# Output gate applied to every expert's rows in the last layer of a hybrid trunk, and its closing sums reordered

**Profile.** The page is one execution under the profiler, slowest core; times in us unless marked ns, Lnnn a source line. Parts: engine busy times, 40 slices in busy tenths (PEclk is TensorE's granted clock), DMA queues, the critical chain, the costliest instruction groups (busy, mean ns, idle before and its releaser), DMA issues.

```text
span 1315.9 us, 17739 instructions
## 1 busy us (share of the span) xinstructions
PE 1161.7 (88%) x7360; PEld 653.9 (50%) x7360; DVE 403.9 (31%) x759; ACT 219.7 (17%) x417; POOL 136.1 (10%) x118
## 2 busy tenths in 40 slices
PE   4899998999999389999999189998999579999875
PEld 1444444767644245654564055554865355645442
DVE  0131123794322741212111423034832531111004
ACT  2120221112220411110010222131121210111101
POOL 0002011550000010000000200211400010000001
PEclk9799999989999779999999689999999879999998
DMA  9222114652370478999997541137517469999995
GB/s 380 108 109 78 65 64 172 245 191 80 134 299 9 184 281 339 399 425 422 427 424 268 165 169 64 64 128 261 218 65 320 160 268 374 411 426 426 428 427 216
DMA packets 34481, 318.87 MB, mean 242 GB/s; under 512 B 6497, under 2 KB 7649, under 8 KB 16737
## 3 DMA queue, kind: packets, MB, share of 16 engines
q1 hardware_dynamic: 22432, 292.03, 55.3%
q10 hardware_dynamic: 7072, 13.11, 2.8%
q0 software_dynamic: 4896, 12.59, 2.7%
HBM read 308.79 MB, written 14.16 MB: 245 GB/s over the span
## 4 chain that ended last, share of the span: by engine, by line
PE 77%; DMA 11%; DVE 7%; ACT 2%; issue 2%; SPq 0%; POOL 0%; DVEq 0%; ACTq 0%; POOLq 0%
PE ps L843 14%; PE ps L1185 12%; PE ps L1087 6%; PE ps L830 6%; PE ps L1217 6%; PE ps L1188 4%; DMA ring<-in_w_mod 3%; DMA arena<-in_w_down 3%; PE ps L776 3%; PE ps L1191 2%; PE ps L1000 2%; DMA arena<-in_w_gate 2%; PE ps L1226 2%; PE ps L1162 2%; PE ps L1016 2%
## 5 line engine op out<-in xcount | busy, mean ns | idle before, releaser
L843 PE MATMUL ps<-ring,featT 128*128 128x512 f32 (+1 forms) x480 | 186.9, 550 | 0.0
L843 PEld LDWEIGHTS ps<-ring,featT 128*128 128x128 f32 x480 | 90.7, 190 | 92.3 <-issue 89.9
L1185 PE MATMUL ps<-arena 128*64 128x256 f32 x896 | 104.5, 387 | 5.9 <-ACT arena L1512 2.4
L2055 DVE TENSOR_TENSOR arena<-arena,ps 128x256 f32<-128x256 f32 (+2 forms) x32 | 15.6, 488 | 254.5 <-PE ps L1185 132.1
L1185 PEld LDWEIGHTS ps<-arena 128*64 128x64 f32 x896 | 64.7, 139 | 43.4 <-issue 15.8
L830 PE MATMUL ps<-featT,ring 128*128 128x512 f32 (+1 forms) x192 | 82.5, 588 | 2.3 <-ACT featT L1337 2.3
L1087 PE MATMUL ps<-ring,featT 128*128 128x512 f32 x192 | 82.7, 592 | 0.0
L2069 DVE COPY arena<-ps 128x512 f32<-128x512 f32 (+2 forms) x30 | 25.0, 834 | 142.2 <-PE ps L1217 65.5
L2314 POOL DMA_INDIRECT arena<-ffn_rows,slot_i x22 | 24.1, 1094 | 412.0 <-DVE slot_i L2047 412.0
L1519 ACT ACTIVATE arena<-ps 128x256 f32<-128x256 f32 (+2 forms) x32 | 14.0, 437 | 308.6 <-PE ps L1185 144.4
L1188 PE MATMUL ps<-arena 128*128 128x512 f32 x128 | 59.5, 622 | 2.3 <-ACT arena L1512 2.3
(11 more groups left out here) (314 smaller groups left out, 1611.2 us busy)
## 6 DMA issues: line engine op xcount, KB each, us to landing
ring<-in_w_mod SPq DMA_DIRECT2D x21, 2048.0 KB, 8.2
arena<-in_w_up SPq DMA_DIRECT2D x20, 2048.0 KB, 16.7
arena<-in_w_gate SPq DMA_DIRECT2D x16, 2048.0 KB, 16.8
ring<-in_w_down SPq DMA_DIRECT2D x12, 2048.0 KB, 13.3
arena<-in_w_down SPq DMA_DIRECT2D x12, 2048.0 KB, 17.7
ring<-in_w_in SPq DMA_DIRECT2D x10, 2048.0 KB, 7.9
ring<-in_w_gate SPq DMA_DIRECT2D x8, 2048.0 KB, 18.9
ring<-in_w_out SPq DMA_DIRECT2D x4, 2048.0 KB, 8.3
```

The costliest lines, as they stand in the source:

```text
L843: o = mm(bank[:, lo:hi], featT[:, k, P * i:P * i + P], W[:, k, lo:hi], start=k == 0, stop=k == KD - 1)
L1185: o = mm(ps[64 * half:64 * half + 64, m, 0:256], X_[:, k, at:at + SMALL_CAP], W[:, k, 256 * half:256 * half + 256], start=k == 0, stop=k = ...
```

**Timings so far.**

| | before |
|---|---|
| time, median of 3 (range) | 1318.07 us (1317.95 to 1320.23) |
| the profiled execution's own time | 1317.74 us |
| its span, first to last instruction | 1315.9 us |
| busy: PE / DVE / ACT / POOL | 88% / 31% / 17% / 10% |
| DVE copies out of PSUM, L2069 (both layers) | x30, 834 ns mean |

**Task.**

```python
for layer in range(DEPTH):                       # DEPTH = 2
    ...                                          # token mixing, residual
    f_l = modulate(rmsnorm(h_lat, norm_ffn[layer]), sh_f, sc_f)
    h_lat = h_lat + g_f * moe_ffn(f_l, router_w, router_b, w_gate[layer], w_up[layer], w_down[layer])
...
def moe_ffn(...):                                # gates: two of 16 experts per token
    for e in range(N_EXPERTS):
        he = jax.nn.silu(t @ w_gate[e]) * (t @ w_up[e])
        out = out + gates[:, e:e + 1] * (he @ w_down[e])
```

**Patch.** In layer 1 every expert's rows are multiplied by the output gate on the way out of PSUM: two operations on 64 partitions instead of one copy, and four more on 32 partitions for a middle expert. The gathered blocks then need only their routing weights: each is added to `h` by one operation on VectorE, and ScalarE's scaling and the later multiplication by the gate drop out. Tile 0's gathered sum stands after expert 14's rows, tile 1's after expert 15's rows.

```diff
@@ ScalarE, experts
-                    for i in range(T):
+                    for i in range(0 if plan.joined else T):
                         t = t0 + i
                         act.wait_ge(S(f"back{2 * i % 4}"), backs(l, 2 * i, first, n_round))
-                        from_ = back_joined[2 * i] if plan.joined else back[2 * i % 4]
-                        A(from_ if plan.joined else tokA[:, t, :], from_, ACT.Identity, scale=gate2[:, 1, t:t + 1]).then_inc(S("half_act"), 1)
+                        A(tokA[:, t, :], back[2 * i % 4], ACT.Identity, scale=gate2[:, 1, t:t + 1]).then_inc(S("half_act"), 1)
@@ VectorE, result(r, q)
-                    if q in plan.joined:
+                    if plan.joined:
+                        bank = 4 if q == NE - 1 else 3
                         for half in range(2):
                             s = slice(64 * half, 64 * half + 64)
-                            o = V.tensor_tensor(Yb[s, q % 2, 0:512], ps[s, 3 + q % 2, :], grow[s, 1, 512 * half:512 * half + 512], ALU.mult)
+                            o = V.tensor_tensor(Yb[s, q % 2, 0:512], ps[s, bank, :], grow[s, 1, 512 * half:512 * half + 512], ALU.mult)
+                        for g in range(4 if plan.middle(q) else 0):
+                            s = slice(32 * g, 32 * g + 32)
+                            o = V.tensor_tensor(Yb[s, q % 2, 512:768], ps[s, 4, 0:256], grow[s, 1, 256 * g:256 * g + 256], ALU.mult)
                         o.then_inc(S("y_dve"), 1)
                         return
@@ VectorE, add_gathered(i)
                     t, q = t0 + i, 2 * i + 1
-                    sum_ = back_joined[2 * i]
-                    dve.wait_ge(S(f"back{q % 4}"), backs(l, q, first, n_round))
-                    dve.wait_ge(S("half_act"), ended(l, first, n_round, i + 1))
-                    V.scalar_tensor_tensor(sum_, back_joined[q], gate2[:, 0, t:t + 1], sum_, ALU.mult, ALU.add
-                                           ).then_inc(S("both_dve"), 1)
-                    dve.wait_ge(S("both_dve"), ended(l, first, n_round, i + 1))
-                    V.tensor_tensor(sum_, sum_, grow[:, t // 2, :], ALU.mult).then_inc(S("gated_dve"), 1)
-                    dve.wait_ge(S("gated_dve"), first * NT + n_round * 2 * T + (2 * i + 1))
-                    V.tensor_tensor(h[:, t, :], h[:, t, :], sum_, ALU.add).then_inc(S("gated_dve"), 1)
+                    for n in range(2):
+                        if n == 1:
+                            dve.wait_ge(S("both_dve"), ended(l, first, n_round, i + 1))
+                        dve.wait_ge(S(f"back{(q - 1 + n) % 4}"), backs(l, q - 1 + n, first, n_round))
+                        V.scalar_tensor_tensor(h[:, t, :], back_joined[q - 1 + n], gate2[:, 1 - n, t:t + 1], h[:, t, :], ALU.mult, ALU.add
+                                               ).then_inc(S(("both_dve", "gated_dve")[n]), 1)
@@ VectorE, add_joined(i)
-                    dve.wait_ge(S("gated_dve"), first * NT + n_round * 2 * T + (2 * i + 2))
+                    dve.wait_ge(S("gated_dve"), ended(l, first, n_round, i + 1))
                     dve.wait_ge(S("join_pe"), n_round * 3 + (i + 2))
@@ VectorE, the order at the end
                         product(r, q)
                         if plan.opens(q) and u + 2 < len(units):
                             who(r, u + 2)
-                        if plan.joined and q == NE - 1:
-                            add_gathered(0)
                         if q > 0:
                             result(r, q - 1)
                         if plan.joined and q == 3:
                             weigh_slots(r)
                     if plan.joined:
-                        add_gathered(1)
+                        add_gathered(0)
                     result(r, NE - 1)
                     if plan.joined:
+                        add_gathered(1)
                         for i in range(T):
                             add_joined(i)
```

**Predicted.** Weight transfers set the last expert stage's pace, with a serial VectorE tail behind them; tile 1's last sum would end between 1305.8 and 1306.4 against 1312.83, saving 6.4 to 7.0 us: 1311.3 us, range 1309.3 to 1313.4.

**Outcome.** About level: a run takes 0.37% less time than it did.

| | before | after |
|---|---|---|
| time, median (range) of 19 runs each | 1318.07 us (1312.81 to 1323.91) | 1313.84 us (1305.72 to 1318.26) |
| ratio to before | | 0.9963 (95% interval 0.9945 to 0.9980) |
| span of the profiled execution | 1315.9 us | 1312.0 us |
| its own time | 1317.74 us | 1313.84 us |

The ratio is a gain of 4.9 us, between 2.6 and 7.2. Single runs of one kernel scatter over some 11 to 13 us, more than the change moves, so the mechanism is read from stretches of the traces.

The account below looks back on a forecast made before the run.

Parts of the forecast that it names:

- the gathers land 0.7 us later: Last expert stage: expert 13's pair takes 1.38 us instead of a 0.70 us copy, so store and gathers come 0.7 later.
- tile 1's second sum: VectorE's tail: tile 1's two halves (2.6 us) follow expert 15's pair, which ends at 1300.7, and end at 1303.3.
- The delayed store: Expert 13's store: behind two more weight transfers (some 5 us each), gathers land 10.3 us late, time about 1320.4; slower 0.03.
- The second (2.88, a little more at a lower clock): TensorE's second join at the end: takes 2.88 us or a little more, ending at about 1304.2 to 1305.1.
- The extra multiplications of the earlier experts lie off the path: Earlier experts of layer 1: at most 4.1 us more on VectorE, which stood idle 6.66 ahead of a later product.

**Why the prediction was nearly right.**

**The main cause.** The kernel is faster because the serial work behind the last weight transfer became shorter. From the start of the last expert's up product to the end of VectorE's last sum it took 28.37 us before and 21.04 after, 20.72 in a second trace. Two things share this about equally. With the new order alone that tail was 24.29 us and the kernel 4.0 us faster (2.2 to 5.8): expert 14's gate multiplication, which had waited for the gathers behind tile 0's sum, runs while they are in flight, and its join follows the last down product directly. With the old order kept and only the fewer operations (two sums per tile instead of three operations and a scaling on ScalarE, the gate applied on the way out of PSUM) the tail was 24.52 us and the kernel 2.9 us faster (1.1 to 4.8).

**The size of the time.** The forecast was a gain of 6.4 to 7.0 us and 1311.3 us, with 1309.3 to 1313.4 as the range. The measured median is 1313.84, 0.4 above that range; the ratio of 0.9963 makes it 1313.2 us, inside. The gain by that ratio is 4.9 us, and its interval, 2.6 to 7.2 us, holds the forecast only near its upper end. The change run again, beside other variants on one chip, gained 8.1 us (5.1 to 11.0), and that interval holds the forecast too. How near a single median comes to the forecast is partly luck, as single runs scatter over 11 to 13 us. In the first pair of traces 3.61 us of the shorter tail are hidden by the stretch ahead of layer 1's experts, whose instructions are the same. In the other five traces that stretch ended at 1065.33 to 1067.53, in the single trace of the kernel before at 1063.92.

**The steps that held.** The forecast let the gathers land 0.7 us later, as expert 13's rows take 1.39 us instead of 0.70. Tile 0's second block landed 13.20 after the start of the last expert's up product, 12.60 before, so 0.6 later. The sign held and the size only roughly: in the second trace of the changed kernel the block landed at 12.89, and with the fewer operations in the old order at 12.73, 0.3 and 0.1 later. In the first trace expert 13's product also ended 0.4 later against the up product, and the store and the gather together took 0.5 less, so the 0.6 is in part luck. Counted from the same start, tile 1's second sum was forecast to end at 18.8 (1303.3 less 1284.46) and ended at 18.64. The delayed store did not fall behind further weight transfers, the way in which the time would have risen: it took 9.85 us to land, 10.06 before.

**The term that was mis-sized.** "The second (2.88, a little more at a lower clock)" put the joins of experts 14 and 15 at the durations of the kernel before. There they ran behind 4.17 and 2.38 us of idle TensorE, at a mean granted clock of 0.67 and 0.50, and took 2.88 and 3.78 us:

```profile
1307.79 3.78 PE L1248 MATMUL ps<-arena 64*128 64x512 f32 x8 [2.38 <-DVE arena L2066]
```

After the change each took 1.99 us at 1.00, the second behind 0.32 us of idle time. With tile 1's sums then ending later than the join, the last sums wait for VectorE alone, and the tail is 0.3 to 0.9 us shorter than forecast. The Trainium skill, page TensorE: Matmul & The Clock Gate, section "What's actually happening", gives the array two clocks, 2.4 GHz when busy and 1.2 GHz when idle; by that rule a join at the lower clock takes about twice as long, and the trace agrees (3.78 us at 0.50, 1.99 at 1.00).

**The step that missed something.** "The extra multiplications of the earlier experts lie off the path" weighed only VectorE's time: at most 4.1 us of work, 3.11 measured, against 6.66 idle. ScalarE issues the stores, in order with its own work. For a middle expert its activation for the next expert stood behind the six store issues before, too, but TensorE's next product did not have to wait for it:

```profile
1176.42 2.88 ACTq L1540 DMA_DIRECT2D expert_rows<-arena  x4
...
1179.47 0.38 ACT L1519 ACTIVATE arena<-ps 128x256 f32<-128x256 f32 x1 [10.62 <-issue]
...
1181.63 3.60 PE L1217 MATMUL ps<-tokA,arena 128*64 128x512 f32 x16
```

The later rows push issues and activation 2.0 us back, counted from the first gate product, and TensorE waits. Timeline of the changed kernel:

```profile
1177.93 1.39 DVE L2066 TENSOR_TENSOR arena<-ps,arena 64x512 f32<-64x512 f32 x2 [6.18 <-PE ps L1221]
...
1179.34 1.72 DVE L2069 TENSOR_TENSOR arena<-ps,arena 32x256 f32<-32x256 f32 x4
...
1181.09 1.79 ACTq L1536 DMA_DIRECT2D expert_rows<-arena  x2
...
1182.91 2.02 ACTq L1540 DMA_DIRECT2D expert_rows<-arena  x4
...
1185.10 0.38 ACT L1519 ACTIVATE arena<-ps 128x256 f32<-128x256 f32 x1 [12.61 <-issue]
...
1185.81 3.65 PE L1217 MATMUL ps<-tokA,arena 128*64 128x512 f32 x16 [0.37 <-ACT arena L1528]
```

The activation at 1185.10 follows the issues of the stores, and TensorE's next product waits 0.37 us for it. The products behind it run 0.6 us later, counted from the first gate product (121.77 for one that began at 121.14 before). At the end of the stage nothing is left of this, since the weight transfers set the pace there: from the first gate product to the last up product it is 220.54 us before and 220.19 after. With the multiplications alone, the end of the program left as it was, that stretch was 220.45 us and the time 0.8 us lower, not clear of noise (from 4.0 lower to 2.2 higher). The conclusion stood, but the transfers carried it, not the idle VectorE.

**What stays open.** Why the traces of the changed kernel reach layer 1's experts late is shown in part. Of the 3.61 us, 2.35 lie in one place of layer 1's token mixing, ahead of everything that the change touches. TensorE waits there for a weight transfer, 2.80 us before and 2.91 after. The stretch behind that wait took 11.30 us at a granted clock of 0.85 before, and 13.65 at 0.63 after. One group of 16 products in it, all at line 776, took 1.07 us before (at 914.67) and 1.93 after (at 916.29). With the new order alone, which adds no multiplication, this group took 1.93 us as well; of three further traces with all the multiplications it took 1.93 in two and 1.07 in one, that of the fewer operations in the old order. So the lower clock there neither needs the multiplications nor follows from them; what sets it in one execution and not in another can't be read from one or two traces of a kernel. A lasting loss by the multiplications of more than 2.2 us is outside the interval of the run with them alone, and a smaller one is not excluded.

**What to carry to other kernels.**

When transfers set the pace, list what runs behind the last one, in the order of each engine's program, and ask of every operation whether its data was there earlier: an operation that waits for a late gather holds up everything behind it on its engine, here 7.5 us for one gate multiplication (16.54 us after the start of the last up product, 9.09 with the new order). Work that can be done while rows leave PSUM, in a stage that waits for weights, cost nothing that could be measured here, but follow its delay to every engine that works in order behind it, here the one that issues the stores. Where runs scatter by more than the change, compare stretches that begin and end at the same instructions.

**What the runs showed of the hardware.**

- An idle gap ahead of a small product can be paid for twice: as the gap, and in a slower product behind it. The eight records of one join took 1.99, 2.88, 3.20, 3.63 and 3.78 us, at mean granted clocks of 1.00, 0.67, 0.60, 0.54 and 0.50 (1.00 is the upper of its two levels, 2.4 GHz, and 0.50 the lower, 1.2 GHz). Those above 1.99 us ran behind idle times of 2.07 to 4.17 us; one behind 1.63 us still took 1.99. In the kernel that had only the extra multiplications both joins took longer, 3.78 us behind 6.23 of idle time and 3.73 behind 1.48, so a gap alone doesn't tell.
- Of two stores of 128 KB each, issued by ScalarE, the one that the gathers waited for took 9.8 to 10.1 us to land in every trace while 2 MB weight transfers were under way. The output's two stores of 512 KB each, issued by SyncE at the end with no load under way, took 2.6 to 2.7 us. The Trainium skill, page DMA: Bandwidth & Descriptors, section "Issuing engines are not separate DMA queues", says that transfers issued by different engines share the same DMA engines; the trace agrees, as the smaller stores took longer beside the loads than the larger ones without them.
